# The up projection of a gated feed-forward layer, taken in pairs of weight tiles

### What is the reference?

```python
def causal_dwconv(x, w, b):            # three taps here
    k_w = w.shape[0]
    seq = x.shape[1]
    xp = jnp.pad(x, ((0, 0), (k_w - 1, 0), (0, 0)))
    return sum(xp[:, k:k + seq] * w[k] for k in range(k_w)) + b

def conv_ffn(u, w_up, conv_w, conv_b, w_down):
    hdn = causal_dwconv(u @ w_up, conv_w, conv_b)
    g, val = jnp.split(hdn, 2, axis=-1)
    return (jax.nn.silu(g) * val) @ w_down

# in the layer, after token mixing and cross-attention:
    h = h + conv_ffn(rmsnorm(h, norm_ffn[l]), ffn_w_up[l], ffn_conv_w[l], ffn_conv_b[l], ffn_w_down[l])
return rmsnorm(h, norm_final)
```

### What does the change do?

Two neighbouring up tiles are taken together: the 16 products of 512 columns of the even tile into bank 0, then those of the odd tile into bank 1, then the 16 products of 256 columns of the even tile, then those of the odd one. Each tile waits for its own bank, `hi` and `lo` as before, and signals its own end. The first two tiles of the first group keep their own order. ScalarE, VectorE and the transfers are not edited.

```diff
+            def wide_pair(n, i):
+
+                turn = i * GROUP
+                for m in (n, n + 1):
+                    pe.wait_ge(S("fconv_raw").sem, i * 8 + (m - N_FFN + 1))
+                    pe.wait_ge(S("hi_ready").sem, turn + m + 1)
+                    for k in range(KD):
+                        pe.matmul(bank[(m - N_FFN) % 2][:, :], hi[:, m % RING, k * P:(k + 1) * P], ux[:, k, :, :].rearrange("p a b -> p (a b)"),
+                                  start=(k == 0), stop=False)
+                for m in (n, n + 1):
+                    pe.wait_ge(S("lo_ready").sem, turn + m + 1)
+                    for k in range(KD):
+                        last = pe.matmul(bank[(m - N_FFN) % 2][:, 0:T], lo[:, m % RING, k * P:(k + 1) * P], uh[:, k, :], start=False,
+                                         stop=(k == KD - 1))
+                    last.then_inc(done, 1)
+
...
                     if first and c < 2:
                         continue
 
-                    pe.wait_ge(S("fconv_raw").sem, i * 8 + (c + 1))
-                    wide_product(n, c % 2, i=i)
+                    if c % 2 == 0:
+                        wide_pair(n, i)
```

### Where does the old version spend its time?

The page is one execution under the profiler, slowest core; times in us unless marked ns, Lnnn a source line. Parts: engine busy times, 40 slices in busy tenths (PEclk is TensorE's granted clock), DMA queues, the critical chain, the costliest instruction groups (busy, mean ns, idle before and its releaser), DMA issues.

```text
span 1164.4 us, 17584 instructions
## 1 busy us (share of the span) xinstructions
PE 1153.1 (99%) x6343; PEld 1000.2 (86%) x6343; DVE 891.6 (77%) x1247; ACT 663.2 (57%) x881; POOL 43.1 (4%) x45
## 2 busy tenths in 40 slices
PE   9999999999999999999999999999999999999997
PEld 9788888988888888888888888888888888888885
DVE  5877998797866779777777777776786777777777
ACT  6747665767554576554555546455544645454455
POOL 0000048000000000000000000000000000000000
PEclk9999999999999999999999999999999999999999
DMA  9986875435756447665757576675857676575851
GB/s 361 326 206 176 226 190 156 125 112 203 265 181 182 154 136 213 193 192 164 215 180 212 184 188 174 190 205 158 221 183 195 182 204 190 163 198 179 217 181 73
DMA packets 303523, 222.74 MB, mean 191 GB/s; under 512 B 11116, under 2 KB 263800, under 8 KB 302328
## 3 DMA queue, kind: packets, MB, share of 16 engines
q1 hardware_dynamic: 303048, 221.24, 64.8%
q10 hardware_dynamic: 432, 0.92, 0.2%
HBM read 220.03 MB, written 2.11 MB: 191 GB/s over the span
## 4 chain that ended last, share of the span: by engine, by line
PE 91%; DVE 3%; DMA 3%; ACT 1%; POOL 1%; issue 0%; SPq 0%; DVEq 0%
PE bank L1594 36%; PE bank L1600 19%; PE bank L1566 10%; PE bank L1567 10%; PE bank L1568 10%; PE bank L1681 1%; DMA arena<-in_x_dram 1%; PE bank L1712 1%; DVE lo L943 1%; DMA raw<-in_w_in_dram 1%; PE bank L1569 1%; PE bank L1570 1%; PE bank L1571 1%; PE bank L1645 1%; DMA raw<-in_cross_wkv_dram 1%; PE bank L1691 1%
## 5 line engine op out<-in xcount | busy, mean ns | idle before, releaser
L943 DVE TENSOR_TENSOR lo<-raw,hi 128x2048 fp32r<-128x2048 f32 x195 | 446.4, 2289 | 112.3 <-ACT hi L473 104.2
L1594 PE MATMUL bank<-ux,hi 128*128 128x512 f32 x1920 | 461.1, 392 | 0.1
L473 ACT CAST hi<-raw 128x2048 fp32r<-128x2048 f32 x194 | 369.8, 1911 | 100.3 <-PE bank L1568 90.3
L1594 PEld LDWEIGHTS bank<-ux,hi 128*128 128x128 f32 x1920 | 353.3, 188 | 70.3 <-DVE ux L995 1.3
L1600 PEld LDWEIGHTS bank<-ux,lo 128*128 128x128 f32 x1920 | 246.1, 191 | 10.1 <-issue 1.0
L1600 PE MATMUL bank<-ux,lo 128*128 128x256 f32 x1920 | 250.9, 283 | 0.0
L1566 PE MATMUL bank<-hi,ch 128*128 128x512 f32 x462 | 180.7, 391 | 0.0
L1567 PE MATMUL bank<-lo,ch 128*128 128x512 f32 x462 | 179.5, 389 | 0.0
L1568 PE MATMUL bank<-hi,cl 128*128 128x512 f32 x462 | 179.5, 388 | 0.0
L897 ACT COPY arena<-bank 128x256 f32<-128x256 f32 x88 | 32.8, 372 | 195.4 <-PE bank L1600 195.3
L1472 DVE SCALAR_TENSOR_TENSOR arena<-arena,vecs 128x255 f32<-128x255 f32 (+1 forms) x176 | 85.1, 484 | 24.4 <-DVE arena L1472 3.6
(11 more groups left out here) (263 smaller groups left out, 911.0 us busy)
## 6 DMA issues: line engine op xcount, KB each, us to landing
raw<-in_ffn_w_up_dram SPq DMA_DIRECT2D x88, 1024.0 KB, 5.8
raw<-in_ffn_w_down_dram SPq DMA_DIRECT2D x44, 1024.0 KB, 5.1
raw<-in_w_in_dram SPq DMA_DIRECT2D x28, 1024.0 KB, 5.8
raw<-in_w_out_dram SPq DMA_DIRECT2D x16, 1024.0 KB, 5.3
raw<-in_cross_wkv_dram SPq DMA_DIRECT2D x6, 1024.0 KB, 11.3
arena<-in_x_dram SPq DMA_DIRECT2D x4, 1024.0 KB, 10.1
raw<-in_cross_wq_dram SPq DMA_DIRECT2D x4, 1024.0 KB, 5.5
raw<-in_cross_wo_dram SPq DMA_DIRECT2D x4, 1024.0 KB, 5.1
```

The lines of the kernel that those rows point to most:

```text
L473: a.mark(act.copy(hi[:, n % RING, :], raw[:, n % RING, :]), S("hi_ready"))
L943: d.mark(dve.tensor_tensor(lo[:, n % RING, :], raw[:, n % RING, :], hi[:, n % RING, :].bitcast(F32), ALU.subtract), S("lo_ready"))
L1594: pe.matmul(bank[b][:, :], hi[:, s, k * P:(k + 1) * P], ux[:, k, :, :].rearrange("p a b -> p (a b)"), start=(k == 0), stop=False)
```

### How long did it take before?

| | |
|---|---|
| time, median of 3 | 1166.07 us (1165.65 to 1166.51) |
| the profiled execution | 1166.19 us, span 1164.4 us |
| granted TensorE clock | 0.998 |
| TensorE products | 1153.1 us busy, 99% of the span |
| TensorE weight loads | 1000.2 us, 86% |
| VectorE | 891.6 us, 77% |
| ScalarE | 663.2 us, 57% |
| up projection and like products, 512 columns (L1594) | 1920 products, 36% of the chain that ended last |
| the same, 256 columns (L1600) | 1920 products, 19% of that chain |

### Faster or slower?

The edit cost 7.3% of the run time.

The changed kernel takes 1250.92 us (median of 5 runs, 1249.45 to 1252.31) against 1166.07 us: a ratio of 1.0728, 95% interval 1.0716 to 1.0740, or 85 us more. The direction and both waits were as forecast; the time lies above the forecast range (1234 us, 1218 to 1246).

The account below looks back on a forecast made before the run. The prediction took TensorE to set the time, never waiting before the change. New waits of 2 x 1.8 + 0.15 + 2.45 = 6.2 us a group, 68 us over eleven groups, took 1166 us to 1234 us, range 1218 to 1246.

Parts of the forecast that it names:

- The direction: Whole kernel: slower by over 0.2%, chance 0.94; the time 1234 us.
- both waits: TensorE in a group: waits for bank 1 in pairs, 2 x 1.8 + 0.15 us, and at the down projection, 2.45 us.
- the two chains: VectorE work after an even tile's end: bank 1 free 7.26 us later, third gated low half 4.25 us after tile 6.
- The way it named to no loss: VectorE reaches both chains earlier than its old spacing says, TensorE keeps pace, 1166 us; within 0.2%: chance 0.03.
- no gain from fewer switches: Up projection on TensorE: flat pitches, 0.228 and 0.12 us a product, so halving the switches gives nothing back.
- 6.2 us of waiting a group: TensorE's waits in one group: 2 x 1.8 + 0.15 + 2.45 us, all on its path.
- tile 3 waits for its bank: Pair (2,3): no low half to store, the chain just fits, TensorE waits 0.1 to 0.2 us.
- tiles 5 and 7 wait for theirs: Pairs (4,5) and (6,7): bank 1 free after 7.26 us, wanted after 5.56; 1.7 us wait plus some 0.1 to wake.
- down projection waits: Third gated low half comes 4.25 us after tile 6, TensorE arrives after 1.91: 2.3 us, 2.45 with the wake.
- the sum: Whole kernel: a loss of 6.2 us a group, over eleven groups 68 us.

### Why was the prediction right on the cause and too small on the size?

**The main cause.** In a pair the even tile ends 1.91 us before the odd one instead of 5.56 us, so VectorE, which sums, filters, gates and splits in one fixed order, gets two tiles almost at once after a stretch in which it had to idle (2.66 us before the sum of tile 4). TensorE then waits for it: 36.4 us for the bank of the next odd tile and 24.8 us for the third gated low half at the down projection, where it never waited before. With four banks for the pairs the first of these waits vanished and the kernel took 1199.6 us instead of 1250.9; with only the first pair of each group kept, after which VectorE has time to catch up, it took 1165.7 us, the time before. The second wait was read from the trace and not removed by itself.

**Right: the two chains.** The prediction forecast two waits of TensorE, from the lengths of two chains of VectorE in the kernel before: 7.26 us from the end of an even tile until the next odd tile's bank is free, and 4.25 us from the end of tile 6 until the third low half is there. After the change they are the same to 0.01 us: tile 2 ended at 889.68 + 16 x 0.12 = 891.60 and the bank was free at 898.43 + 0.42 = 898.85, 7.25 us; tile 6 ended at 915.82 + 1.92 = 917.74 and the low half at 921.99, 4.25 us. The chains start from the tile's end and did not shrink when that end moved. The way it named to no loss, that VectorE reaches them earlier than its old spacing says, did not come about: VectorE kept to program order and waited 2.66 us for tile 4 with the filter of tile 3 ready. The Trainium skill says the same, "PSUM — Partial Sum Buffer", "Engine vs sequencer instructions": the queues of VectorE and ScalarE are strictly first in, first out. The trace agrees, with the 2.66 us.

**Right: no gain from fewer switches.** The prediction expected nothing from fewer switches between products of 512 and of 256 columns, since each kind comes at its own flat pitch (0.228 and 0.12 us); a pair without waits takes 11.09 us against 11.13.

**Mis-sized: the group.** The prediction summed 6.2 us of waiting a group; a group without a fall of the clock is 72.97 - 66.29 = 6.68 us longer:

| loss of a group, us | predicted | measured |
|---|---|---|
| tile 3 waits for its bank | 0.15 | 0.24 |
| tiles 5 and 7 wait for theirs | 2 x 1.8 | 1.94 + 1.92 |
| down projection waits | 2.45 | 2.47 |
| first product after that wait | not counted | about 0.1 |
| sum | 6.2 | 6.7 |

Part of the gap is the restart: after a wait the first product reaches the second one 0.33 us later (922.12 to 922.45) instead of 0.23. That is 0.1 us for each wait. The whole gap is 11 x (6.68 - 6.2) = 5 us. This takes all groups alike. The first and the last have shorter waits (1.3 and 2.00 us), but together with the stretches ahead of and behind them they lost 13.3 us, as much as two others.

**Missing: the clock.** The step that failed was the sum: it multiplied the waits by eleven groups and let every product run at the old pace, so it put the clock after a new wait at nothing, without a reason. In 7 of 11 groups the granted clock fell from 1.00 to 0.50 right after the wait at the down projection, and the products there started 0.43 us apart instead of 0.23. Such a group is 74.57 - 72.97 = 1.6 us longer: 7 x 1.6 = 11 us. Nine products that nobody reads, put into that wait, kept the clock at 1.00 and brought the kernel from 1250.9 to 1239.3 us: 11.6 us less, and inside the forecast range of 1218 to 1246. The down projection began only 0.08 us sooner after the up projection there, so what came back was the clock. The Trainium skill, "TensorE: Matmul & The Clock Gate", "Wait — 56ns, not 53.3ns?", gives 426.7 ns from start to start for 512 columns at the lower of the two clocks; the trace agrees with 0.43 us.

**The account.** 68 us forecast, 5 us more in the waits, 11.6 us for the clock: 84.6 us; measured 84.9.

**What stays open.** No run here shows why a wait of the same 2.31 us is followed by a fall in some groups and not in others (7 of 11 after the change, 4 of 11 with four banks). Nor did any run change the order of VectorE's work, so how much of the two waits another order would take back is not shown.

### What carries over to other kernels?

Before work is regrouped on the engine that sets the time, follow the chain that each finished piece starts on the other engines, from that piece's end to whatever waits for it, and compare it with the new distance: an engine that is idle for 23% of the span can still be too late when its work comes in a bunch and its order is fixed. Mending only the last place helps in part if the delay is older: with the last two tiles of each group put back in the old order the kernel took 1208.7 us instead of 1250.9, but TensorE still waited 1.5 us at the down projection, because VectorE came 2.85 us late out of the pair before (it summed tile 6 at 821.84, 3.45 us after its end, where 0.6 is usual). A new wait of TensorE like the one of 2.31 us here should be priced with the clock too; products whose results nobody reads, put into the wait, are a way to measure that part.

### What did the runs show of the hardware that was not expected?

Waits of 2.31 us, and one of 2.00 us in the first group, were followed by a fall of TensorE's granted clock from 1.00 to 0.50 for about 3.4 us, though not each time; the fall begins shortly after the products have set in again, not in the wait (917 to 920 us: 1.00; 920 to 923: 0.98; 923 to 926: 0.50). The wait of 2.00 us and the clock after it:

```profile
477.79 0.50 PE L1566 MATMUL bank<-hi,ch 128*128 128x512 f32 x1 [2.00 <-DVE cl L1506]
```

```profile
478.00:479.00 1.00, 1.00 (x5) 0.82 (x5) 1.00 (x1) 0.00 (x0) 0.00 (x0) 1.00 0.00 0
480.00:481.00 1.00, 1.00 (x4) 0.81 (x3) 0.86 (x3) 0.10 (x1) 0.00 (x0) 0.50 0.00 0
```

With the bank waits of 1.66 us alone (products put into the longer wait), and with waits of at most 1.7 us (the last two tiles in the old order), there was no fall in any group.
